# Delta rule: other order of transfers, and the first block solve shared between VectorE and GpSimd

### Which function is being tuned?

```python
def gated_delta_rule(q, k, v, g, beta, state):
    ...
    g_cum = jnp.cumsum(g, axis=-1)
    ...
    decay = jnp.exp(jnp.where(causal, g_cum[..., :, None] - g_cum[..., None, :], -jnp.inf))
    k_beta = k * beta[..., None]
    m = jnp.where(strict, jnp.einsum('nhcid,nhcjd->nhcij', k_beta, k) * decay, 0.0)
    eye = jnp.eye(c, dtype=f32)
    t_inv = lax.linalg.triangular_solve(m + eye, jnp.broadcast_to(eye, m.shape),
                                        left_side=True, lower=True, unit_diagonal=True)
    u = t_inv @ (v * beta[..., None])
    w = t_inv @ (k_beta * jnp.exp(g_cum)[..., None])
    qk = jnp.where(causal, jnp.einsum('nhcid,nhcjd->nhcij', q, k) * decay, 0.0)

    def step(s, xs):
        q_c, k_c, u_c, w_c, qk_c, g_c = xs
        v_new = u_c - w_c @ s
        o_c = (q_c * jnp.exp(g_c)[..., None]) @ s + qk_c @ v_new
        g_last = g_c[..., -1:]
        s = s * jnp.exp(g_last)[..., None] + jnp.einsum(
            'nhck,nhcv->nhkv', k_c * jnp.exp(g_last - g_c)[..., None], v_new)
        return s, o_c
```

### What was edited?

It changes the order of work in `gdn` alone. The tail of the logits waits for one memset (`ba_cleared`) instead of all constants; the first keys wait for three memsets (`key_cleared`) instead of all zeros; the memsets of `x` move behind the rates; TensorE, ScalarE and VectorE no longer wait for the output weights, `same_block` and the state before the rates. The kv loads of the sample and of chunks 0 to 2 move into the loop of the scores, as does the sample's round trip through DRAM. In the first group's solve VectorE does rows 0 to 8 of the inverse, and GpSimd rows 9 to 30.

```diff
+MINE = 9
...
@@ block.sync
             sp.dma_start(ba[:, 0:NCH], vb_dram[0:SEQ, SBW:].rearrange("(j p) c -> p j c", p=P)).then_inc(ba_in, 16)
-            for dst, src in ((rate, rate_dram), (out_w, out_w_dram), (same_block, same_block_dram)):
-                sp.dma_start(dst[:], src).then_inc(const_in, 16)
-            sp.wait_ge(const_set, 1)
+            sp.dma_start(rate[:], rate_dram).then_inc(rate_in, 16)
+            sp.wait_ge(ba_cleared, 1)
             sp.dma_start(ba[0:TS, NCH], vb_dram[SEQ:, SBW:]).then_inc(ba_in, 16)
-            sp.wait_ge(zeros_set, 1)
+            sp.wait_ge(key_cleared, 1)
...
             for n in range(ALL + 3):
                 if n < ALL:
                     load_key(ORDER[n])
-                if n == 0:
+                if n == 2:
+                    for dst, src in ((out_w, out_w_dram), (same_block, same_block_dram)):
+                        sp.dma_start(dst[:], src).then_inc(const_in, 16)
                     sp.dma_start(state[:, 1], state_dram.rearrange("h k v -> k h v")).then_inc(state_in, 16)
+                if n == GROUP:
+                    sp.wait_ge(zeros_set, 1)
+                    load_kv(SAMPLE)
+                    for j in range(3):
+                        load_kv(j)
                 if n >= 3:
                     j = ORDER[n - 3]
                     store_blocks(j)
                     if j == SAMPLE:
-                        load_kv(SAMPLE)
                         sp.wait_ge(s_block_stored, 16)
                         sp.dma_start(s_blk[:].rearrange("h i c -> h (i c)"), s_block).then_inc(s_block_in, 16)
                     elif j % GROUP == GROUP - 1:
                         load_blocks(j // GROUP)
-            for j in range(3):
-                load_kv(j)
-            sp.wait_ge(s_solve_done, 1)
-            sp.dma_start(s_solved, s_x[:].rearrange("h c i -> h (c i)")).then_inc(s_solve_stored, 16)
-            sp.wait_ge(s_solve_stored, 16)
-            sp.dma_start(y_s[0:TS, :, 0:TS], s_solved.rearrange("h (c i) -> c h i", i=TS)).then_inc(y_s_in, 16)
+                    if j == GROUP + 1:
+                        sp.wait_ge(s_solve_done, 1)
+                        sp.dma_start(s_solved, s_x[:].rearrange("h c i -> h (c i)")).then_inc(s_solve_stored, 16)
+                        sp.wait_ge(s_solve_stored, 16)
+                        sp.dma_start(y_s[0:TS, :, 0:TS], s_solved.rearrange("h (c i) -> c h i", i=TS)).then_inc(y_s_in, 16)
             store_solved(0)
...
@@ block.gpsimd
-            for s in (key[:, 4], kv[:, 4], q[:], gate[:]):
-                pool.memset(s, 0.0)
+            pool.memset(key[:, 4], 0.0)
+            pool.memset(q[:], 0.0)
+            pool.memset(gate[:], 0.0).then_inc(key_cleared, 1)
+            pool.memset(kv[:, 4], 0.0)
...
-            pool.wait_ge(const_set, 1)
+            pool.wait_ge(x_set, 1)
+            pool.wait_ge(block_in[0], 16)
+            for c in range(MINE, BLK - 1):
+                rest = BLK - 1 - c
+                t, inv, low = part_1[:, MINE:c + 1, 0:rest], x[:, 0], blk[:, 0]
+                pool.tensor_tensor(t, inv[:, MINE:c + 1, c:c + 1].to_broadcast([P, c + 1 - MINE, rest]),
+                                   low[:, c + 1:BLK, c].rearrange("p (a i) -> p a i", a=1)
+                                   .to_broadcast([P, c + 1 - MINE, rest]), ALU.mult)
+                pool.drain()
+                ins = pool.tensor_tensor(inv[:, MINE:c + 1, c + 1:BLK], inv[:, MINE:c + 1, c + 1:BLK], t, ALU.subtract)
+                if c == BLK - 2:
+                    ins.then_inc(solve_done, 1)
+                pool.drain()
             pool.wait_ge(block_in[1], 16)
...
@@ block.tensor
-            pe.wait_ge(const_in, 16 * 3)
             pe.wait_ge(rates_set, 1)
-            pe.wait_ge(state_in, 16)
...
                 elif step in ("old0", "old1"):
                     if j == SAMPLE:
+                        pe.wait_ge(state_in, 16)
                         dve("scores", ORDER[-1])
...
@@ block.scalar
-            act.wait_ge(const_in, 16 * 3)
-            act.wait_ge(const_set, 1)
             act.wait_ge(logits_set, 1)
...
             act.wait_ge(egc_set, 1)
+            act.wait_ge(const_set, 1)
...
@@ block.vector
+            dve.memset(ba[:, NCH], 0.0).then_inc(ba_cleared, 1)
...
-            for s in (state[:, 0], ba[:, NCH], ss[:], x[:], s_x[:]):
-                dve.memset(s, 0.0)
...
             dve.sem_inc(logits_set, 1)
+            dve.tensor_copy(later[:], four(consts["later"][:]))
+            dve.drain()
+            dve.sem_inc(const_set, 1)
...
             dve.scalar_tensor_tensor(k_scale[:], k_scale[:], -1.0, beta[:], ALU.mult, ALU.mult)
+            for s in (state[:, 0], x[:], s_x[:]):
+                dve.memset(s, 0.0)
...
-            def eliminate(inv, low, size, c):
+            def eliminate(inv, low, size, c, of):
 
-                left = size - 1 - c
-                t = part[0:inv.shape[0], 0:c + 1, 0:left]
+                left, n = size - 1 - c, min(c + 1, of)
+                t = part[0:inv.shape[0], 0:n, 0:left]
...
             for c in range(BLK - 1):
-                eliminate(x[:, 0], blk[:, 0], BLK, c)
+                eliminate(x[:, 0], blk[:, 0], BLK, c, MINE)
```

More of the change, by code:

```diff
@@ L1305, in gdn @@
         q_in, gate_in = ([st.sem(f"{s}{b}") for b in range(4)] for s in ("q_in", "gate_in"))
-        const_in, ba_in, state_in, const_set = (st.sem(s) for s in ("const_in", "ba_in", "state_in", "const_set"))
+        const_in, ba_in, ba_cleared, state_in, const_set = (st.sem(s) for s in (
+            "const_in", "ba_in", "ba_cleared", "state_in", "const_set"))
+        rate_in, key_cleared = st.sem("rate_in"), st.sem("key_cleared")
+        x_set = st.sem("x_set")
         zeros_set, cleared = st.sem("zeros_set"), st.sem("cleared")
@@ L1383, in store_solved @@
             def store_solved(n):
-                sp.wait_ge((solve_done, solve_done_1)[n], 1)
+                sp.wait_ge((solve_done, solve_done_1)[n], 2 - n)
                 sp.dma_start(solved_t[n * P:(n + 1) * P], x[:, n].rearrange("p c i -> p (c i)")).then_inc(solve_stored[n], 16)
@@ L1651, in _ @@
                     if j != SAMPLE and group < NGROUP and j == max(0, GROUP * group - 2):
-                        act.wait_ge((solve_done, solve_done_1)[group], 1)
+                        act.wait_ge((solve_done, solve_done_1)[group], 2 - group)
                         nc.scalar.copy(blk[:, group], x[:, group].rearrange("p c i -> p i c")).then_inc(turned_done, 1)
@@ L1697, in _ @@
             tt = dve.tensor_tensor
+            dve.memset(ba[:, NCH], 0.0).then_inc(ba_cleared, 1)
             dve.memset(ones[:], 1.0)
             dve.memset(eps[:], EPS)
-            for s in (state[:, 0], ba[:, NCH], ss[:], x[:], s_x[:]):
-                dve.memset(s, 0.0)
[L1702 to L1705, removed]
+            dve.memset(ss[:], 0.0)
             dve.tensor_copy(ident_r[:], consts["ident"][:])
             dve.tensor_copy(from_here[:], four(consts["from_here"][:]))
[L1708 to L1711, removed]
+            dve.wait_ge(rate_in, 16)
             dve.wait_ge(ba_in, 32)
@@ L1745, in _ @@
             dve.scalar_tensor_tensor(k_scale[:], k_scale[:], -1.0, beta[:], ALU.mult, ALU.mult)
+            for s in (state[:, 0], x[:], s_x[:]):
+                dve.memset(s, 0.0)
             dve.drain()
+            for n in range(NGROUP):
+                dve.memset(x[:, n].rearrange("p c i -> p (c i)")[:, 0::BLK + 1], 1.0)
+            dve.memset(s_x[:].rearrange("p c i -> p (c i)")[:, 0::TS + 1], 1.0)
+            dve.drain()
+            dve.sem_inc(x_set, 1)
             pe = lambda s, j: dve.wait_ge(pe_step, at_pe[s, j])
             act = lambda s, j: dve.wait_ge(act_step, at_act[s, j])
-            def eliminate(inv, low, size, c):
-                left = size - 1 - c
-                t = part[0:inv.shape[0], 0:c + 1, 0:left]
-                tt(t, inv[:, 0:c + 1, c:c + 1].to_broadcast([inv.shape[0], c + 1, left]),
-                   low[:, c + 1:size, c].rearrange("p (a i) -> p a i", a=1).to_broadcast([inv.shape[0], c + 1, left]), ALU.mult)
+            def eliminate(inv, low, size, c, of):
+                left, n = size - 1 - c, min(c + 1, of)
+                t = part[0:inv.shape[0], 0:n, 0:left]
+                tt(t, inv[:, 0:n, c:c + 1].to_broadcast([inv.shape[0], n, left]),
+                   low[:, c + 1:size, c].rearrange("p (a i) -> p a i", a=1).to_broadcast([inv.shape[0], n, left]), ALU.mult)
                 dve.drain()
-                ins = tt(inv[:, 0:c + 1, c + 1:size], inv[:, 0:c + 1, c + 1:size], t, ALU.subtract)
+                ins = tt(inv[:, 0:n, c + 1:size], inv[:, 0:n, c + 1:size], t, ALU.subtract)
                 dve.drain()
@@ L1778, in _ @@
             for c in range(TS - 1):
-                eliminate(s_x, s_blk, TS, c)
+                eliminate(s_x, s_blk, TS, c, TS)
             dve.sem_inc(s_solve_done, 1)
```

### Where does the old version spend its time?

How to read it: one execution, slowest core, us unless ns; L and a number is a source line. 1 busy time by engine, 2 the same in 40 slices (tenths; PEclk the granted TensorE clock), 3 DMA queues, 4 the chain that set the end, 5 groups by cost and what they waited for, 6 DMA issues and landing times. The chain is left out here.

```text
span 1267.2 us, 19613 instructions; the slowest of 8 cores (1243.8 to 1267.2 us)
## 1 busy us (share of the span) xinstructions
PE 1054.8 (83%) x7284; PEld 894.1 (71%) x7284; DVE 642.6 (51%) x1354; ACT 567.5 (45%) x1142; POOL 343.0 (27%) x366
## 2 busy tenths in 40 slices
PE   0899799986999999379999999387389995689996
PEld 0899799986988989244444444186278885689996
DVE  3886101131456554447877787426434542455663
ACT  3443100131455464448777777242235553344433
POOL 2452000002112210059888887400235000000000
PEclk9999899997999999769999999688679997798898
DMA  5343211352021210284646442045324421825441
GB/s 148 101 127 86 93 50 51 121 156 93 21 100 34 103 47 31 108 272 141 213 136 227 135 153 68 9 93 130 107 60 106 93 45 34 284 103 180 152 151 35
DMA packets 123128, 139.22 MB, mean 110 GB/s; under 512 B 38538, under 2 KB 98954, under 8 KB 121114
## 3 DMA queue, kind: packets, MB, share of 16 engines
q1 hardware_dynamic: 111082, 93.20, 25.7%
q0 software_dynamic: 9216, 33.56, 7.9%
q10 hardware_dynamic: 2736, 11.21, 2.3%
HBM read 112.95 MB, written 24.99 MB: 109 GB/s over the span
## 5 line engine op out<-in xcount | busy, mean ns | idle before, releaser
L275 PE MATMUL projg_acc<-xh,projg_w_hi 128*128 128x412 f32 (+2 forms) x352 | 123.8, 352 | 11.7 <-POOL projg_w_lo L309 11.7
L309 POOL TENSOR_TENSOR projg_w_lo<-projg_w_raw,projg_w_hi 128x1024 fp32r<-128x1024 f32 x12 | 37.9, 3159 | 325.7 <-ACT projg_w_hi L305 325.7
L276 PE MATMUL projg_acc<-xl,projg_w_hi 128*128 128x412 f32 (+2 forms) x352 | 122.0, 347 | 0.0
L277 PE MATMUL projg_acc<-xh,projg_w_lo 128*128 128x412 f32 (+2 forms) x352 | 122.0, 347 | 0.0
L275 PE MATMUL proj_acc<-xh,proj_w_hi 128*128 128x412 f32 (+2 forms) x256 | 85.4, 334 | 13.8 <-DVE proj_w_lo L309 13.8
L844 PE MATMUL attn_z<-attn_sp,consts 128*128 128x258 f32 (+2 forms) x256 | 90.9, 438 | 0.0
L277 PE MATMUL proj_acc<-xh,proj_w_lo 128*128 128x412 f32 (+2 forms) x256 | 85.0, 332 | 0.0
L276 PE MATMUL proj_acc<-xl,proj_w_hi 128*128 128x412 f32 (+2 forms) x256 | 85.0, 332 | 0.0
L275 PE MATMUL finish_acc<-finish_xn_hi,finish_w_hi 128*128 128x266 f32 x256 | 77.6, 303 | 4.8 <-DVE finish_xn_lo L2013 4.8
L817 POOL TENSOR_TENSOR attn_acc<-attn_acc,attn_sp 128x516 f32<-128x516 f32 (+1 forms) x60 | 77.0, 1283 | 12.5 <-DVE attn_sp L1169 8.7
L239 PE MATMUL rows_acc<-rows_hi,xh 128*128 128x260 f32 x272 | 79.6, 293 | 0.4 <-DVE rows_lo L252 0.4
(11 more groups left out here) (312 smaller groups left out, 2764.8 us busy)
## 6 DMA issues: line engine op xcount, KB each, us to landing
finish_w_raw<-in_w_finish SPq DMA_DIRECT2D x48, 512.0 KB, 3.6
tmp_gdn_kv<-projg_y ACTq DMA_DIRECT2D x8, 1028.0 KB, 5.4
proj_w_raw<-in_w_proj SPq DMA_DIRECT2D x16, 512.0 KB, 5.4
gdn_kv<-tmp_gdn_kv SPq DMA_DIRECT2D x16, 512.0 KB, 4.8
rows_x<-in_x SPq DMA_DIRECT2D x15, 512.0 KB, 4.6
projg_w_raw<-in_w_gdn SPq DMA_DIRECT2D x12, 512.0 KB, 3.4
out_vb<-rows_out SPq DMA_DIRECT2D x16, 260.0 KB, 4.8
out_k<-proj_out SPq DMA_DIRECT2D x4, 1028.0 KB, 4.8
```

The lines of the kernel that those rows point to most:

```text
L275: pe.matmul(out, w_hi(c), x_hi(c), start=(c == 0), stop=False)
L276: pe.matmul(out, w_hi(c), x_lo(c), start=False, stop=False)
L277: mm = pe.matmul(out, w_lo(c), x_hi(c), start=False, stop=(c == KC - 1))
L309: eng.tensor_tensor(self.lo[:, n % self.splits], self.raw[:, n % self.raws], self.hi[:, n % self.splits].bitcast(F32), ALU.subtract).then_ ...
```

### How fast was the old version?

| | before |
|---|---|
| time, median of 3 runs | 1264.36 us (1264.24 to 1344.17) |
| the profiled execution: its time | 1269.0 us |
| its span, slowest core | 1267.2 us |
| its span, other cores | 1243.8 to 1258.8 us |
| PE busy | 1054.8 us, 83% |
| DVE busy | 642.6 us, 51% |
| ACT busy | 567.5 us, 45% |
| POOL busy | 343.0 us, 27% |

### Did it help?

The edit saved 0.79% of the run time.

| | before | changed |
|---|---|---|
| time, median | 1264.64 us (4 runs) | 1253.99 us (4 runs, 1252.52 to 1256.05) |
| ratio to before, 95% interval | | 0.9921 [0.9908, 0.9934] |
| the profiled execution: its time | 1269.0 us | 1254.18 us |
| its span, slowest core | 1267.2 us (core 2) | 1252.4 us (core 0) |
| its span, other cores | 1243.8 to 1258.8 us | 1237.5 to 1251.7 us |

The kernel is 0.8% faster, some 10.0 us (0.0079 x 1264.4), inside the forecast range and 5 us short of the forecast size.

The account below looks back on a forecast made before the run. The delta-rule stage was taken as serial up to its first chunk, then an unchanged chain at 7.4 us a chunk. Savings of 3 + 5.7 + 6.4, about 15 us, gave 1249 us, range 1241 to 1257.

Parts of the forecast that it names:

- 3 us at the start of the solve: Delta-rule stage, before the first solve: sums 7 us earlier, less 4 us for moved kv loads, start it about 3 us earlier.
- 5.7 us in the solve: First group's solve: capping VectorE at nine rows takes away 2,024 of 5,456 elements, at 2.8 ns an element, 5.7 us.
- 6.4 us in the hand-over to the first chunk: From solve to first chunk: the second store follows ScalarE's 1.9 us turn instead of waiting, which gives back 6.4 us.
- false waits at the start of the stage: Head: sums waited for the sample's state and VectorE for the logits' tail; logits could come some 3 us sooner.
- SyncE's order in the hand-over: Solve ends at 904.6, but its store is issued only at 912.97, behind the kv loads and the sample's round trip.
- TensorE's first sums would come 7 us earlier: Head: without the state wait and with sooner logits, sums start near 819.5 instead of 826.54, 7 us earlier.
- I take 4 us off the 7: Scores: four kv loads between SyncE's stores, competing with keys and block stores, give back 4 us of the head's 7.
- The cap at nine rows: First solve: VectorE's operations limited to nine rows, taking 2,024 of 5,456 elements from it, 5.7 us.
- strongest way to the other side: Kv loads delay keys, stores and round trip by over 10 us while engines slow each other in the solve: 1267 us.
- GpSimd would need about 25 us and end before VectorE: First solve: GpSimd's 22 columns, 253 to 790 ns for the first operation, need about 25 us, ending before VectorE's 32.

### Why was the prediction right, and which terms were mis-sized?

The prediction said 1249 us, from 3 us at the start of the solve, 5.7 us in the solve and 6.4 us in the hand-over to the first chunk. The kernel took 1254 us, a ratio of 0.9921 [0.9908, 0.9934], about 10 us less than before. The direction and the range were right, and so was the account of the false waits at the start of the stage and of SyncE's order in the hand-over. Two terms were mis-sized, and at the first chunk's matmul the change brought half of the 15 us.

- The main cause of the gain is the earlier head, the part of the stage up to TensorE's first sums. It was said that TensorE's first sums would come 7 us earlier once they no longer wait for the sample's state and the logits come sooner. They came 6.8 us earlier (14.98 to 8.16 us from the stage's first transfer, medians of the cores). With the head alone changed, the kernel had a ratio of 0.9961 [0.9946, 0.9977], some 4.9 us, and reached the next stage 6.0 us earlier; with everything but the head, 0.9982 [0.9967, 0.9997], some 2.3 us, and 0.9 us at the next stage. So the head is the largest single part.
- The trace of the changed kernel alone would not show this. There the first solve starts 55.35 us into the stage, as late as before (55.14), and the hand-over, from the end of that solve to the first chunk's matmul, is 5.5 us shorter; one could take the hand-over for the cause. But the kv loads pay for it: four of them (1.5 MB) now stand between the stores of the scores' blocks, and three of the four had stood in the hand-over. With the four loads alone put back, the solve started 6.0 us earlier, the hand-over was 6.5 us longer, and the ratio was 0.9925.
- The step that missed, first term: "I take 4 us off the 7" for kv loads between the block stores. It was 6.0 to 6.4 us: the solve started at 49.3 us with the loads put back and at 55.4 with them in place, and at 61.6 against 55.1 where the head was left as before. The prediction named SyncE's issue time (4.69 us for three loads in the trace of before) and that the loads compete with keys and block stores, but took for both together less than the issue time alone. The timeline shows both: 5.01 us for the loads, 3.27 instead of 1.9 us for the next stores, and a key load that left TensorE idle for 5.42 us (the longest such wait on the core shown of before was 3.68 us).
- The step that missed, second term: 5.7 us in the solve. It was 2.2 us (37.97 to 35.75). The cap at nine rows does take 5.7 us off VectorE's work: with GpSimd's rows left out, its 62 operations took 19.4 us busy instead of 24.9 and the solve 32.4 us. But with GpSimd at work beside them the same operations took 22.7 us, and the solve 3.4 us longer; all of that fell on the 38 operations that started before GpSimd was done (17.1 against 13.6 us on the slowest core), and none on the 24 behind it (5.7 us in both). The prediction took the price of one element from a trace in which GpSimd was idle during that solve, and put this delay at nothing in its sum; it named it only in its strongest way to the other side. The Trainium skill, page "SBUF — State Buffer", section "Who interferes with whom", says: "A DVE instruction with two SBUF inputs contends with a GpSimd instruction that reads SBUF". The trace agrees: each operation of the elimination reads two tiles of SBUF, on both engines, and the same operation of 198 elements took 0.70 us beside GpSimd and 0.52 us without.
- The hand-over: 6.4 us were said, 5.5 us measured (15.37 to 9.85). With the solve on VectorE alone it was 8.75 us: there the load of the second group's blocks goes out 2.3 us ahead of the first store of solved blocks, where the shared solve leaves 0.96 us between them, and the second store landed after 2.6 us instead of 3.7. That these transfers slow each other is read from the landings, not isolated. The shared solve's 2.2 us were worth 1.2 us at the first matmul, hardly more than the cores scatter, and nothing at the start of the next stage (253.81 us into the stage with it, 253.85 without).
- That GpSimd would need about 25 us and end before VectorE was right: it took 24 us, and its last operation stood at 893.21 us, VectorE's at 904.93.
- The three terms as measured are -0.2, 2.2 and 5.5 us, together 7.5; the first chunk's matmul came 7.7 us earlier, and the next stage started 6.9 us earlier. The time of the slowest core fell by about 10 us. So some 3 us of the gain in time were not seen inside the stage, and the prediction has no term for them. With these 7 us alone the time would have been near 1257 us, the upper edge of the range: that it fell well inside it is in part luck. Where the 3 us lie stays open; the start of the next stage itself scatters by 7 us between the cores. The two profiles seem to place 2 us in the last stage, which the change doesn't touch: it took 186.6 us before and 184.6 after (medians of the cores, one execution of each). But this stands only on cores 0 to 3 of that one execution of before, which at 1269.0 us was slower than three of its four timed ones (1264.2 to 1264.9): these cores had a granted clock of 0.86 to 0.88 in the stage and took 189.1 us, where cores 4 to 7 had 0.91 to 0.93 and took 183.3; after, the same cores 4 to 7 took 183.4. So it says nothing about the change. In the two profiled executions, before and after, the last stage of the core with the longest span (us, busy us of PE, PEld, DVE, ACT, POOL with counts, PEclk, DMA share, GB/s) reads:

```profile
...
1076.00:1267.00 191.00, 160.64 (x1184) 157.84 (x1184) 104.51 (x211) 76.34 (x119) 0.00 (x0) 0.86 0.45 150
...
```

```profile
...
1067.00:1252.00 185.00, 155.61 (x1184) 152.81 (x1184) 103.89 (x211) 76.35 (x119) 0.00 (x0) 0.92 0.48 155
...
```

The granted clock, a mean over its two levels of 1.2 and 2.4 GHz, is 0.86 and 0.92 of the full one, and TensorE's busy time goes from 160.64 to 155.61 us for the same 1184 matmul records.

### What carries over to other kernels?

Before a transfer is moved off a critical hand-over, look whether the place it goes to has room on the DMA engines and in the issuing engine's program: 1.5 MB of loads cost 6 us in both places here, and moving them was worth nothing, where taking false waits off the head (for the state and the constants, before the first sums) was worth 5 us. Follow a saving to the end of its stage: 2.2 us less in the solve were 1.2 us at the next consumer and nothing to be seen at the start of the next stage. When work is shared between VectorE and GpSimd, take the price of an operation from a stretch in which both already run, with the same kinds of operands, and not from one in which one of them is idle: here the saving was 5.7 us of VectorE's work by the one price and 2.2 us measured.

### What did the runs show of the hardware?

- VectorE and GpSimd, each with operations of two SBUF inputs: VectorE's busy time for the same 62 operations was 22.7 us beside GpSimd and 19.4 us without (17% more), all of the difference while GpSimd was working.
- A 512 KB store to DRAM landed after 2.6 us when two other transfers of 512 KB had been issued 4.3 and 2.0 us ahead of it, after 3.7 us when they had been issued 2.9 and 2.0 us ahead, and after 6.1 us behind 1.5 MB of loads and two such transfers. In this last case the engines were full for about 9 us, in which 3 MB moved.
- Four kv loads issued back to back held SyncE for 5.01 us, where one alone, later in the stage, took it 0.43 us. So the time that an engine needs to issue a transfer isn't fixed. What held it there was not shown.
